# The down projection of 15 pairs of ff tiles as seven block products

**Profile.** The page is one execution under the profiler, slowest core; times in us unless marked ns, Lnnn a source line. Parts: engine busy times, 40 slices in busy tenths (PEclk is TensorE's granted clock), DMA queues, the critical chain, the costliest instruction groups (busy, mean ns, idle before and its releaser), DMA issues.

```text
span 2788.1 us, 42200 instructions
## 1 busy us (share of the span) xinstructions
PE 2552.7 (92%) x15508; PEld 2388.6 (86%) x15508; DVE 1742.2 (62%) x2474; ACT 1095.0 (39%) x1921; POOL 896.4 (32%) x740
## 2 busy tenths in 40 slices
PE   5999999868888969997899999899999999999995
PEld 4999999747777757775899999899999999999995
DVE  3798779566776746745577777754444465444446
ACT  3545545357767764554433333340101124011012
POOL 2566567322323211001565565311212212122121
PEclk8999999979999989998999999999999999999998
DMA  7345345253333326965798787687657659576574
GB/s 259 113 159 188 121 157 182 74 124 86 93 94 97 99 70 195 276 202 147 282 345 309 290 323 288 234 269 261 236 195 249 241 175 300 200 253 236 195 249 134
DMA packets 262598, 557.60 MB, mean 200 GB/s; under 512 B 25266, under 2 KB 163506, under 8 KB 250626
## 3 DMA queue, kind: packets, MB, share of 16 engines
q1 hardware_dynamic: 189906, 331.19, 36.1%
q0 software_dynamic: 50688, 207.64, 21.6%
q10 hardware_dynamic: 21808, 16.09, 2.1%
HBM read 404.70 MB, written 150.18 MB: 199 GB/s over the span
## 4 chain that ended last, share of the span: by engine, by line
PE 40%; issue 4%; DVE 3%; DMA 3%; POOL 1%; ACT 1%; SPq 0%; DVEq 0%; ACTq 0%; POOLq 0%
PE p_z L2353 24%; PE p_y L2375 16%; DMA w_parts<-p_c 1%; DMA p_c<-w_parts 1%; DMA o_parts<-p_o 1%; POOL p_o L2298 1%; POOL p_c L2147 0%; DVE p_T_lo L2226 0%; DVE p_tt L2548 0%; DVE p_y L2597 0%; DVE ffn_wraw L2196 0%; DVE p_rstd L2590 0%; ACT p_o L2400 0%; DVE p_E L2219 0%; DVE p_E L2579 0%
## 5 line engine op out<-in xcount | busy, mean ns | idle before, releaser
L2353 PE MATMUL p_z<-p_T_hi,p_c 128*128 128x342 f32 (+1 forms) x3696 | 915.1, 323 | 20.3 <-PEq L1317 8.2
L2353 PEld LDWEIGHTS p_z<-p_T_hi,p_c 128*128 128x128 f32 x3696 | 655.6, 191 | 25.2 <-issue 15.6
L2353 PE MATMUL p_z<-p_T_lo,p_c 128*128 128x342 f32 (+1 forms) x1848 | 596.4, 323 | 0.0
L2375 PE MATMUL p_y<-p_f_hi,p_o 128*128 128x342 f32 (+1 forms) x2112 | 534.3, 323 | 20.6 <-POOL p_o L2298 7.4
L2375 PEld LDWEIGHTS p_y<-p_f_hi,p_o 128*128 128x128 f32 x2112 | 375.8, 191 | 25.3 <-issue 10.6
L2574 DVE TENSOR_TENSOR p_y<-p_y 128x342 f32<-128x342 f32 (+1 forms) x480 | 239.1, 509 | 198.7 <-PE p_y L2375 198.6
L359 POOL TENSOR_TENSOR p_w_lo<-p_wraw,p_w_hi 128x1024 fp32r<-128x1024 f32 x100 | 294.0, 2949 | 205.2 <-ACT p_w_hi L434 204.9
L2147 POOL DMA_DIRECT2D p_c<-w_parts x308 | 163.0, 530 | 607.2 <-PE p_z L2353 604.7
L2353 PEld LDWEIGHTS p_z<-p_T_lo,p_c 128*128 128x128 f32 x1848 | 352.2, 191 | 0.5 <-issue 0.2
L2375 PE MATMUL p_y<-p_f_lo,p_o 128*128 128x342 f32 (+1 forms) x1056 | 341.0, 323 | 0.0
L394 PE MATMUL p_proj<-p_h_hi,p_w_hi 128*128 128x412 f32 (+1 forms) x800 | 285.5, 357 | 8.8 <-DVE p_h_lo L612 8.7
(11 more groups left out here) (302 smaller groups left out, 4214.1 us busy)
## 6 DMA issues: line engine op xcount, KB each, us to landing
p_c<-w_parts POOLq DMA_DIRECT2D x308, 512.0 KB, 5.7
w_parts<-p_c SPq DMA_DIRECT2D x154, 512.0 KB, 4.3
p_wraw<-w_in SPq DMA_DIRECT2D x100, 512.0 KB, 4.8
p_o<-o_parts POOLq DMA_DIRECT2D x44, 1024.0 KB, 6.8
o_parts<-p_o SPq DMA_DIRECT2D x22, 1024.0 KB, 4.9
p_ada<-w_ada SPq DMA_DIRECT2D x32, 512.0 KB, 4.4
sq_group<-z SPq DMA_DIRECT2D x110, 128.0 KB, 3.2
p_graw<-w_ffn SPq DMA_DIRECT2D x11, 1024.0 KB, 7.0
```

The costliest lines, as they stand in the source:

```text
L2353: mm = pe.matmul(out[:, 0:W], c[r][:, a, k, :], b[j][:, k, 0:W], start=i == 0, stop=i == 11)
L2375: mm = pe.matmul(Y[q % YB][:, 0:W], o[s][:, a, m, :], b[s][:, n, 0:W], start=s == 0 and i == 0, stop=s == 1 and i == 2)
```

**Timings so far.**

| what | value |
| --- | --- |
| median of 3 executions | 2789.65 us |
| the profiled execution: time, span | 2790.03 us, 2788.1 us |
| busy over the span | PE 92%, DVE 62%, ACT 39%, POOL 32% |
| share of the chain that ended last, products of gate and up (L2353) | 24% |
| share of the chain that ended last, down projection (L2375) | 16% |
| matmuls of L2353 | 3696 + 1848 |
| matmuls of L2375 | 2112 + 1056 |
| loads of stored weight parts by POOL's queue: gate and up | 308 of 512 KB, 5.7 us to landing |
| loads of stored weight parts by POOL's queue: down | 44 of 1024 KB, 6.8 us to landing |
| stores of down weight parts | 22 of 1024 KB, 4.9 us to landing |

**Task.**

```python
D_MODEL = 1024
D_FF = ((8 * D_MODEL + 3 * 256 - 1) // (3 * 256)) * 256      # 2816 = 22 tiles of 128
...
    h = _rmsnorm(x, g_pre_ffn) * (1.0 + sc_f) + sh_f
    gate, up = jnp.split(jnp.einsum('btd,df->btf', h, w_ffn_in), 2, axis=-1)
    f = jnp.einsum('btf,fd->btd', jax.nn.silu(gate) * up, w_ffn_out)
    x = x + gt_f * _rmsnorm(f, g_post_ffn)
```

**Modification.** Of the second and third groups' 11 pairs each, 7 and 8 are taken as seven block products: 28 output tiles of 3 matmuls, two behind every product of the two steps after the pair. ACT copies the first such sums, DVE adds the later ones to seven running sums, which lie in y and in the buffers of h; eight additions per group merge them into y. DVE makes four differences of f per pair and splits three more of them; POOL makes four sums of the raw down weights per pair. The down parts are no longer stored: raw down weights of every pair in the second and third groups are loaded by SyncE's queue (1 MB per pair, where 2 MB of parts were loaded) and split again by ACT and POOL. The load of h for the third group moves from the fourth step of the group before to its twentieth.

```diff
+SEVEN = {1: range(1, 8), 2: range(1, 9)}
+    def seven(d):
+        return d >= FT and d % FT // 2 in SEVEN[group(d)]
     def pieces(u):
-        if u % FT == 2 and u > FT:
+        t = u % FT
+        if t >= 2 and seven(u - u % 2 - 2):
+            return [2] * NPR
+        if t == 2 and u > FT:
             return [0, 0, 0, 0, 2, 3, 3]
...
+            if seven(u - 2):
+                pair = [("p", u - 2, i, m) for i in range(NPR) for m in range(4)]
+            else:
+                pair = [("y", u - 2, n, m) for n in range(2) for m in range(KT)]
...
+    F_OF = [(0, 0), (0, 1), "t2", "t3", (1, 0), (1, 1), "t4"]
+        for i, at in enumerate((-3, -1, 1, 2, 4, 6, 6) if seven(d) else (-4, -3, -2, 0)):
+            part_at.setdefault(divmod(e + at, NPR), []).append((d, i, Q + i))
...
         @block.sync
-                if 0 < u <= FT:
-                    store("o", u - 1)
-                    if u < FT:
-                        load_o(u)
+                if 0 < u < FT:
+                    load_o(u)
+                if u in raw_at and raw_at[u] % FT != 2:
+                    load_raw_o(raw_at[u])
...
-                if t == 3 and G + 1 < NGR:
+                if t == (19 if G else 3) and G + 1 < NGR:
                     for n in range(2):
                         load_h(sp, G + 1, n)
                 if t == 0 and G:
                     for n in range(2):
                         load_x(G - 1, n)
+                    load_raw_o(FT * G + 2)
...
         @block.gpsimd
-                    pool.dma_start(o[u % 2][:], io["o_parts"][u % FT]).then_inc(o_part[u % 2], 16)
+            def low_part(d, i, Q):
+                wait_hi(pool, "q", Q)
+                to = o_part(Q)
+                pool.tensor_tensor(to[:, 1], part_of(d, i), to[:, 0].bitcast(F32), ALU.subtract).then_inc(S["lo"], 1)
+            def low_parts(u, j):
+                for d, i, Q in part_at.get((u, j), ()):
+                    low_part(d, i, Q)
+                    if seven(d) and i in (0, 4):
+                        for name in ("s3", "s1", "s2") if i == 0 else ("s4",):
+                            sum_o(d, name)
+                for j in range(NPR):
+                    low_w(pool, NPR * u + 5 + j)
+                    low_parts(u, j)
...
         @block.tensor
+                elif x[0] == "p":
+                    _, d, i, m = x
+                    W, Q = HW[group(d)], first_part[d] + i
+                    hi, lo = f_part(d, F_OF[i])
+                    f_ready(pe, d, F_OF[i])
+                    wait_lo(pe, "q", Q)
+                    w = o_part(Q)
+                    pe.matmul(Y[q % YB][:, 0:W], w[:, 0, m, :], hi[:, 0:W], start=True, stop=False)
+                    pe.matmul(Y[q % YB][:, 0:W], w[:, 0, m, :], lo[:, 0:W], start=False, stop=False)
+                    mm = pe.matmul(Y[q % YB][:, 0:W], w[:, 1, m, :], hi[:, 0:W], start=False, stop=True)
...
         @block.vector
+            def sum_f(d, name):
+                W = HW[group(d)]
+                B11, B12, B21, B22 = (cg(d + k, n)[:, 0:W] for k in range(2) for n in range(2))
+                if name == "t1":
+                    wait_f(dve, d, "f", 1)
+                    ins = dve.tensor_tensor(B11, B12, B11, ALU.subtract)
...
+            def mix(u, j):
+                for G, i in mix_at.get((u, j), ()):
...
+                    dve.tensor_tensor(to, to, more, ALU.add).then_inc(S["mix"], 1)
```

More of the change, by code:

```diff
@@ L1952 @@
 A11, A12, A21, A22 = (slice(4 * i, 4 * i + 4) for i in range(4))
+R11, R21, R12, R22 = (slice(4 * i, 4 * i + 4) for i in range(4))
+SEVEN = {1: range(1, 8), 2: range(1, 9)}
 EARLY = ROWS.index((FB[0] + 2 * HW[0] - 1) // P) + 1
@@ L1961, in group @@
         return u // FT
+    def seven(d):
+        return d >= FT and d % FT // 2 in SEVEN[group(d)]
     def pieces(u):
-        if u % FT == 2 and u > FT:
+        t = u % FT
+        if t >= 2 and seven(u - u % 2 - 2):
+            return [2] * NPR
+        if t == 2 and u > FT:
             return [0, 0, 0, 0, 2, 3, 3]
-        if u % FT == 3 and u > FT:
+        if t == 3 and u > FT:
             return [3, 3, 2, 0, 0, 0, 0]
@@ L1983, in ffn, with copied, f_events @@
         order.append(("sum", NGR - 1, n))
-    added = [sum(x[0] == "y" for x in order[:q + 1]) for q in range(len(order))]
-    done = {}
+    added = [sum(x[0] != "sum" for x in order[:q + 1]) for q in range(len(order))]
+    adds = [q for q, x in enumerate(order) if x[0] != "sum"]
+    def copied(q):
+        x = order[q]
+        return x[1] % FT == 0 or (x[0] == "p" and x[1] % FT == 2 and x[2] < 4)
+    turned = {q for p, q in zip(adds, adds[1:]) if copied(p) != copied(q)}
+    F_OF = [(0, 0), (0, 1), "t2", "t3", (1, 0), (1, 1), "t4"]
+    first_part, parts = {}, 0
+    for d in range(FT, NU4, 2):
+        first_part[d] = parts
+        parts += NPR if seven(d) else 4
+    done, part_end = {}, {}
     for q, x in enumerate(order):
         if x[0] == "y":
-            for d in (x[1], x[1] + 1):
-                done[d], done[d, x[2]] = q + 1, q + 1
+            _, d, n, m = x
+            done[d, n] = done[d + 1, n] = done[d, (0, n)] = done[d, (1, n)] = done[d] = done[d + 1] = q + 1
+            if d >= FT:
+                for k in range(2):
+                    part_end[first_part[d] + 2 * (m // 4) + k] = q + 1
+        if x[0] == "p":
+            done[x[1]] = q + 1
+            done[x[1], F_OF[x[2]]] = part_end[first_part[x[1]] + x[2]] = q + 1
+    sevens = [d for d in range(0, NU4, 2) if seven(d)]
+    x_before = dict(zip(sevens[1:], sevens))
+    part_at, raw_at = {}, {}
+    for d, Q in first_part.items():
+        e = NPR * (d + 2)
+        raw_at[d if d % FT == 0 else d + 1] = d
+        for i, at in enumerate((-3, -1, 1, 2, 4, 6, 6) if seven(d) else (-4, -3, -2, 0)):
+            part_at.setdefault(divmod(e + at, NPR), []).append((d, i, Q + i))
+    def f_events(u):
+        names = [("f", 0), ("lo", 0), ("f", 1)]
+        if not seven(u - u % 2):
+            return names + [("lo", 1)]
+        return names + (["t2", "t4", "t3", "lot2", "lot3", ("lo", 1), "lot4"] if u % 2 else ["t1", "lot1"])
+    f_at, count = {}, 0
+    for u in range(NU4):
+        for name in f_events(u):
+            count += 1
+            f_at[u, name] = count
+        f_at[u, "last"] = count
+    mix_at = {}
+    for G, r in SEVEN.items():
+        e = NPR * (FT * G + 2 * r[-1] + 2)
+        for i in range(8):
+            mix_at.setdefault(divmod(e + (8, 9, 11, 13, 14, 15, 16, 17)[i], NPR), []).append((G, i))
     with ExitStack() as ctx:
@@ L2010, in ffn @@
             o = [buf(f"o{i}", [P, 2, KT, P], F32R) for i in range(2)]
-            cg = [buf(f"cg{n}", [P, HM]) for n in range(2)]
+            cg_even = [buf(f"cg{n}", [P, HM]) for n in range(2)]
             tt = buf("tt", [P, HM])
@@ L2033, in ffn @@
         SPLIT["o", FT - 1] = len(SPLIT) + 1
-        STORE = {x: k for k, x in enumerate(SPLIT)}
+        for Q in range(parts):
+            SPLIT["q", Q] = len(SPLIT) + 1
         S_ADD = {"s3": 1, "s1": 2, "s2": 3, "s4": 4}
         COMB = {"c11": 1, "u2": 2, "t": 3, "c22": 4, "u4": 5, "c21": 6, "c12": 7}
-        FV = {("f", 0): 1, ("lo", 0): 2, ("f", 1): 3, ("lo", 1): 4}
         UNIT = {("silu", 1): 1, ("p1", 0): 2, ("fhi", 1): 3, ("silu", 0): 4, ("fhi", 0): 5}
@@ L2066, in wait_f, with wait_x, cg, f_part @@
         def wait_f(e, u, kind, n):
-            e.wait_ge(S["f"], 4 * u + FV[kind, n])
+            e.wait_ge(S["f"], f_at[u, (kind, n)])
+        def wait_x(e, u, name):
+            e.wait_ge(S["f"], f_at[u, name])
+        def cg(u, n):
+            return (mods["cg_odd"] if u > FT and u % 2 else cg_even)[n]
+        def f_part(d, key):
+            if key in ("t2", "t3", "t4"):
+                i = ("t2", "t3", "t4").index(key)
+                return [b[:, i, :] for b in mods["x_parts"]]
+            return [b[key[0]][:, key[1], :] for b in (f_hi, f_lo)]
+        def f_ready(e, d, key):
+            if key == (0, 1) and seven(d):
+                wait_x(e, d, "lot1")
+            elif key in ("t2", "t3", "t4"):
+                wait_x(e, d + 1, "lo" + key)
+            else:
+                wait_f(e, d + key[0], "lo", key[1])
+        def o_part(Q):
+            return o[Q % 4 // 2][:, :, 4 * (Q % 2):4 * (Q % 2) + 4, :]
+        def sums_of(d, i):
+            return (E[0][:, 0:4], E[0][:, 4:8], E[1][:, 0:4], E[1][:, 4:8],
+                    y[:, 0:4, 0], y[:, 0:4, 1], y[:, 4:8, 0])[i]
+        def total(x):
+            W = HW[group(x[1])]
+            return y[:, x[3], x[2], 0:W] if x[0] == "y" else sums_of(x[1], x[2])[:, x[3], 0:W]
+        def part_of(d, i):
+            if not seven(d):
+                return graw[1][:, (R11, R12, R21, R22)[i], :]
+            return s3[:] if i == 3 else graw[1][:, (R11, R21, R11, None, R12, R12, R22)[i], :]
+        def wait_raw_o(e, d):
+            e.wait_ge(g_in[1], 16 * (FT // 2 + (d - FT) // 2 + 1))
+        def wait_o_sum(e, d, name):
```

(174 more changed lines are left out.)

60 lines of the change are left out of this document (25 added, 35 removed).

**Forecast.** The prediction took TensorE, issuing matmuls back to back, to bound the two groups in which the change acts. From 2789.65 us it took 28.4 us for fewer matmuls and added 4 us for merges and turns: 2765 us, range 2756 to 2787.

**After the run.** The edit saved 1.1% of the run time.

The kernel after takes 2761.19 us (median of four executions, 2759.53 to 2769.34) beside 2792.09 us for the kernel before on the same chip (the same three executions and one more): a ratio of 0.9893, with a 95% interval of 0.9875 to 0.9911, or some 31 us less. The profiled executions take 2760.98 and 2790.03 us, with spans of 2759.3 and 2788.1 us.

What follows compares the result with a forecast made beforehand.

Steps and rivals of the forecast that it cites:

- The saving: In the second and third groups each pair drops from 96 to 84 matmuls, 1.89 us, 28.4 us over 15 pairs.
- What was added lies beside the path: DVE's added 9.7 us a pair and POOL's 16 us fit beside TensorE's matmuls; DVE reaches 29 of some 39.8 us.
- The 4 us allowed for merges and turns: Eight merging additions per group and late parts at the turns of the groups may hold tiles back: 4 us added.
- The way to a slower kernel: POOL's queue delays gate and up loads; TensorE stands 3 us in each of 15 pairs, about 2835 us; slower: 0.10.

**Why the prediction was right, and where its sizes were off.**

**The main cause.** TensorE issues matmuls back to back in the second and third groups, and the change takes 180 of them away (15,508 to 15,328). That is what made the kernel faster. With the 12 matmuls of each of the 15 pairs added back and all else of the change kept, the kernel took 2794.1 us, the time of before (ratio 1.0005, 0.9993 to 1.0017). With the seven products undone and the new path of the weights kept, it took 2793.35 us (0.9998, 0.998 to 1.0015). The change itself takes 2761.19 us (0.9893, 0.9875 to 0.9911).

**The saving.** The forecast took 12 matmuls at 0.158 us a pair and 28.4 us in all. A steady pair (one behind the first steps of a group) went from 41.65 to 39.58 us, 2.07 us. Adding the 12 back brought it to 41.47 us, so 1.89 us of it is the count, as forecast. The other 0.17 us a pair, some 2.6 us over 15, is no matter of count: 264 matmuls take 41.65 us in the old order and 41.47 us in the new one, 157.8 and 157.1 ns each. It isn't the smaller loads either, since with the seven products undone and the smaller loads kept a pair took 41.63 us. Some 0.07 us of it is a single gap: once in every steady pair of the old order two matmuls start 0.22 to 0.23 us apart instead of 0.16 (in the kernel before one pair's at 2097.45 and 2097.68 us), and in the steady pairs with seven products none do. What makes this gap, and the rest, was not tried.

**What was added lies beside the path.** The forecast had DVE at 29 us a pair and POOL at 24; over six steady pairs of 39.58 us DVE was busy 162.29 / 6 = 27.0 us and POOL 131.78 / 6 = 22.0 us, and TensorE never stood. That held.

**The 4 us allowed for merges and turns.** This is the term that was mis-sized: in the profiled executions merges and turns came to -0.9 us, with the saving of the pairs taken out. The eight additions that merge the seven sums into y cost 0.7 us a group. The turn to the third group, its first steps, took 2.9 us more than before, and the turn to the second group 5.3 us less. There the kernel before had stood in the group's fifth step for gate and up parts that had not landed, 3.1 us and then some 6 us at a granted clock of 0.50, a loss of some 6 us in all that the forecast did not see. With the down weights taken off POOL's queue that wait is gone, also where only this part of the change was kept. The step into the third group is 2.7 us longer, with the whole change and with this part alone; TensorE's waits for DVE's splits there grow from 1.8 to 4.0 us.

A further part is the granted clock: the same matmuls at the two turns took 143.4 us in the profiled execution of the change, at 0.94 and 0.98, and 148.6 us in that of the kernel with 12 matmuls a pair added back, at 0.91 and 0.93. The kernel before, the one with the seven products undone and the one with them in the second group alone had 0.91 at the first of these turns too. There is one profile of each kernel, so whether the change has a part in this or its profiled execution was lucky is open. The medians of the change and of the kernel with 12 matmuls a pair added back lie 32.9 us apart, where the count gives 28.4. So the 4 us by which the measured time lies under the forecast 2765 us are the allowance not spent, the faster cadence and in part the clock at the turns, and single microseconds can't be told apart. That the forecast came so near is in part luck: 2.6 us of cadence and 5.3 us at one turn, which it did not count, stand against 4.3 us at the other turn and the merges.

**The way to a slower kernel.** The forecast feared that POOL, held by a split or a wait for raw weights, would hold back the loads of the gate and up parts that it issues. In the change as made this does not happen. With the loads of the raw down weights of each group's first two pairs put behind the loads of x and the stores of y it does: at the first of the two turns ACT stood 22.1 us for a raw load, POOL 24.8 us for ACT and TensorE 14.3 us for gate and up parts (28.8 us over the whole kernel), and the kernel took 2810.98 us (ratio 1.006, 1.004 to 1.0081). The fear was right in kind; it strikes at the two turns and not in each pair, and here the place of four loads in SyncE's queue decides between 1.1% faster and 0.6% slower. The prediction did not name that order as a condition of its sum.

**What to carry to other kernels.**

Where TensorE is full, count its instructions: here seven products for eight paid what the count says, because the engines that take the extra sums had room, and room is read from the stretch (DVE 46% and POOL 20% of 400 us inside the second group before), not from the whole span. Before giving a waiting compute step to an engine that also issues loads, follow what stands behind it in its program: here raw loads issued later at two turns, the first by 69 us, stopped the loads of other weights and cost 49.8 us where 14 to 20 were expected. Test a count by adding it back with everything else kept; that told the count from the path here.

**What the runs showed of the hardware.**

Beside POOL's work some of DVE's took longer, and it cost TensorE nothing here. Groups by line and shape in the kernel after, 1910 to 2167 us, first DVE's (busy us and mean ns of one, then idle time ahead and its releaser):

```profile
L2785 DVE TENSOR_TENSOR p_E<-p_E,p_y 128x342 f32<-128x342 f32 x96 | 46.1, 509 | 22.5 <-PE p_y L2504 22.5
...
L2727 DVE TENSOR_TENSOR p_cg<-p_cg,p_up 128x342 f32<-128x342 f32 x7 | 6.7, 957 | 2.3 <-ACT p_cg L2569 2.3
...
L2727 DVE TENSOR_TENSOR p_cg_odd<-p_cg_odd,p_up 128x342 f32<-128x342 f32 x6 | 3.0, 508 | 0.0
```

The same view of POOL:

```profile
L2402 POOL TENSOR_TENSOR p_o<-p_graw,p_o 128x512 fp32r<-128x512 f32 x41 | 54.5, 1333 | 27.9 <-ACT p_o L2535 27.7
```

Two such products, in the timeline of DVE:

```profile
2006.86 0.51 DVE L2727 TENSOR_TENSOR p_cg_odd<-p_cg_odd,p_up 128x342 f32<-128x342 f32 x1
...
2026.65 0.98 DVE L2727 TENSOR_TENSOR p_cg<-p_cg,p_up 128x342 f32<-128x342 f32 x1
```

POOL's splits at the same times, in its timeline:

```profile
2004.96 1.29 POOL L2402 TENSOR_TENSOR p_o<-p_graw,p_o 128x512 fp32r<-128x512 f32 x1 [0.73 <-ACT p_o L2535]
...
2024.71 2.55 POOL L2402 TENSOR_TENSOR p_o<-p_graw,p_o 128x512 fp32r<-128x512 f32 x2 [1.47 <-ACT p_o L2535]
```

The product of two SBUF tiles took 957 ns in the steps where it starts while a split of POOL runs (at 2026.65 us, with POOL's second split running to 2027.26), 508 ns in the steps where none runs beside it (at 2006.86 us, after POOL's split had ended at 2006.25), and 513 ns before the change. DVE's splits that began ahead of POOL's kept their 0.51 us (at 2024.34 us, POOL's at 2024.71), and the addition of a PSUM tile its 509 ns. The Trainium skill, GPSIMD Engine Reference, section Specifications, has GpSimd's SBUF interfaces shared with VectorE, with contention for DVE instructions that have two SBUF inputs. The trace agrees, with 957 against 508 ns.

A matmul of 342 columns comes every 157.1 to 157.8 ns at the full granted clock. The Trainium skill, TensorE: Matmul & The Clock Gate, section Back-to-back issue gap, gives columns / 2.4 + 2.5 ns for a matmul by itself, 145 ns as an estimate for 342, and says that weight loads take part in the spacing of a stream. The measured spacing is 12 to 13 ns longer than that estimate, and the measurement decides; which part the weight loads have in it no run here shows.
